# The second block's down projection: plain fp32 on the 64 returned tokens, its two feature halves on the two column halves of the TensorE array

### Which function is being tuned?

```python
def conv_ffn(h, w_up, conv_w, conv_b, w_down):
    a, g = jnp.split(h @ w_up, 2, axis=-1)
    return (a * jax.nn.gelu(dwconv_centred(g, conv_w, conv_b), approximate=False)) @ w_down
...
        x = x + g1 * y
        x = x + g2 * conv_ffn(modulate(rms_norm_2(x, p['norm2']), sh2, sc2), *p['ffn'])
```

### What was edited?

- `ndown` joins `PLAIN`: its weights are no longer split, and TensorE multiplies them in plain fp32. All splitting for it goes: `split_piece` and `split_next("ndown", ...)` on ACT and DVE, `fn_high` on ACT, fn_lo on POOL.
- The convolution's taps, the gelu and fn are made only on the 64 returned tokens (128x64 in place of 128x96); nt and gs stay at 96. All 22 tiles of fn are kept (before: two).
- The stationary operand of `ndown` is now 128 x 64. The half with output features 0 to 511 goes to PSUM partitions 0 to 63, the other to partitions 64 to 127 of the same bank, so the two halves use the two column halves of the array.
- ACT copies the lower 64 partitions of that bank and DVE the upper ones; four transposes of 128 x 128 take the place of eight; the four pairs of outputs are finished in the order 0, 2, 1, 3.
- All units after `na_v` 3 use one ring of 17 slots (0 to 2, then 3 to 8, 15, 16, 9 to 14) and are loaded in the order of use.

```diff
-PLAIN = {"na_q", "na_o", "nup"}
+PLAIN = {"na_q", "na_o", "nup", "ndown"}
...
-NARROW = FT // 2
-NARROW_SLOTS = [0, 1, 2, 12, 13]
-LAST_RING = [15, 16, 9, 10, 11, 14]
+LATE_RING = [3, 4, 5, 6, 7, 8, 15, 16, 9, 10, 11, 12, 13, 14]
...
-LOAD_AFTER = {("nup", i): ("ndown", j) for j, i in enumerate([3, 4, 11, 13, 15, 17, 19, 21])}
...
+OUT_ORDER = (0, 2, 1, 3)
...
-            for u in LOADS[3:]:
-                load(INDEX[u])
-            for p in range(4):
-                sp.wait_ge(y_done, p + 1)
+            for n in range(3, len(UNITS)):
+                load(n)
+            for j, p in enumerate(OUT_ORDER):
+                sp.wait_ge(y_done, j + 1)
                 sp.dma_start(out[:, 2 * p:2 * p + 2, :], y[:, 2 * p:2 * p + 2, :]).then_inc(y_out, 16)
...
-            for i in range(FT):
-
-                pool.wait_ge(fn_h, i + 1)
-                pool.tensor_tensor(fn_lo[:, i, :], fn[:, i % 2, :], fn_hi[:, i, :].bitcast(F32), ALU.subtract).then_inc(fn_l, 1)
...
-                if i:
-                    fn_high(i - 1)
...
-                if i >= PIECE_FROM:
-                    split_piece(i - PIECE_FROM)
-            fn_high(FT - 1)
-            for i in range(FT // 2):
-                split_next("ndown", i)
...
-            act.activation(yt[:, 0, :], ps[0:T2, 2 * slot("ndown", 0), :], ACT.Copy).then_inc(yt_done, 1)
+            act.activation(yt[0:64, :], ps[0:64, 2 * slot("ndown", 0), :], ACT.Copy).then_inc(yt_done, 1)
...
-                if i > PIECE_FROM:
-                    split_piece(i - 1 - PIECE_FROM)
...
-                own, tmp = rows(gc[:, b, :], QUERY_COLS), rows(gt[:, b, :], QUERY_COLS)
-                tap = lambda x: gs[:, b, :, x:x + QUERY_COLS]
+                own, tmp = rows(gc[:, b, :], OUT_COLS), rows(gt[:, b, :], OUT_COLS)
+                tap = lambda x: gs[:, b, :, returned.start + x:returned.start + x + OUT_COLS]
...
-                if i >= 2:
-
-                    dve.wait_ge(fn_l, i - 1)
-                v_.scalar_tensor_tensor(fn[:, b, :], nt[:, b, 0, :], nshift[:, b, 0:1], gl[:, b, :], ALU.add, ALU.mult).then_inc(fn_done, 1)
-            split_piece(FT - 1 - PIECE_FROM)
-            for i in range(FT // 2):
-                split_next("ndown", i)
+                v_.scalar_tensor_tensor(rows(fn[:, i, :], OUT_COLS), rows(nt[:, b, 0, :], QUERY_COLS)[:, :, returned], nshift[:, b, 0:1],
+                                        rows(gl[:, b, :], OUT_COLS), ALU.add, ALU.mult).then_inc(fn_done, 1)
             dve.wait_ge(*done("ndown", FT // 2 - 1))
-            v_.tensor_copy(yt[:, 1, :], ps[0:T2, 2 * slot("ndown", 0) + 1, :]).then_inc(yt_done, 1)
...
+            v_.tensor_copy(yt[64:P, :], ps[64:P, 2 * slot("ndown", 0), :]).then_inc(yt_done, 1)
+            for p in OUT_ORDER:
+                dve.wait_ge(yt_ps, p % 2 + 1)
...
             for i in range(FT // 2):
-                w_h, w_l = weights("ndown", i)
+                w, _ = weights("ndown", i)
                 for k in (2 * i, 2 * i + 1):
-                    pe.wait_ge(fn_l, k + 1)
+                    pe.wait_ge(fn_done, k + 1)
                     for half in range(2):
-                        w = slice(D * (k - 2 * i) + 512 * half, D * (k - 2 * i) + 512 * half + 512)
-                        last = product(ps[0:T2, 2 * slot("ndown", 0) + half, :], fn_hi[:, k, :], fn_lo[:, k, :], w_h[:, w], w_l[:, w],
-                                       k == 0, k == FT - 1)
+                        at = D * (k - 2 * i) + 512 * half
+                        last = mm(ps[64 * half:64 * half + 64, 2 * slot("ndown", 0), :], fn[:, k, :], w[:, at:at + 512],
+                                  start=k == 0, stop=k == FT - 1, skip_group_check=True)
                 last.then_inc(pe_done, 1)
 
             pe.wait_ge(yt_done, 2)
-            for half in range(2):
-                for c in range(4):
-                    last = nc.tensor.transpose(ps[:, 4 + half, T2 * c:T2 * c + T2], yt[:, half, P * c:P * c + P], ident[0:T2, 0:T2])
-                last.then_inc(yt_ps, 1)
+            for c in range(4):
+                last = nc.tensor.transpose(ps[:, 4 + c // 2, P * c:P * c + P], yt[:, P * c:P * c + P], ident)
+                if c % 2:
+                    last.then_inc(yt_ps, 1)
```

More of the change, by code:

```diff
@@ L112 @@
 RAW_SLOTS, WIDE_SLOTS, LATE_SLOTS, ALL_SLOTS, HALF, QUARTER, STATS_AT, WARM = 3, 9, 15, 17, 1024, 512, 5, 6
-NARROW = FT // 2
-NARROW_SLOTS = [0, 1, 2, 12, 13]
-LAST_RING = [15, 16, 9, 10, 11, 14]
+LATE_RING = [3, 4, 5, 6, 7, 8, 15, 16, 9, 10, 11, 12, 13, 14]
 SLOT, SLOT_BEFORE, SLOT_USE = [], [], []
[L117 to L125, removed]
+_last, _uses = {}, {}
+_from = INDEX["na_v", 3] + 1
+_ring = [(_from + _j) % RAW_SLOTS for _j in range(RAW_SLOTS)] + LATE_RING
+for _n in range(len(UNITS)):
+    _s = _n % RAW_SLOTS if _n < _from else _ring[(_n - _from) % len(_ring)]
     SLOT.append(_s)
@@ L130 @@
     _last[_s] = _n
-PIECE_FROM, PIECE = FT - 12, 512
-PIECES_MORE = 12 - 3
-LOAD_AFTER = {("nup", i): ("ndown", j) for j, i in enumerate([3, 4, 11, 13, 15, 17, 19, 21])}
-LOADS = []
-for _u in UNITS:
-    LOADS += [u for u in (_u, LOAD_AFTER.get(_u)) if u and u not in LOADS]
 def unit_cols(name, i):
@@ L322, in program @@
         gs = place("gs", G + 12864, [P, 2, GRID_H, QUERY_COLS + 2])
[L323 to L329, removed]
+        gc = place("gc", G + 13088, [P, 2, TOUT])
+        gt = place("gt", G + 13280, [P, 2, TOUT])
+        gl = place("gl", G + 13472, [P, 2, TOUT])
+        fn = place("fn", G + 5376, [P, FT, TOUT])
+        yt = place("yt", G + 9600, [P, 512])
         y = place("y", G + 15776, [P, KT, TOUT])
@@ L403, in program @@
             "ns_ps", "ns_max", "ns_exp", "ns_rden", "ns_norm", "np_ps", "np_sb", "no_ps", "no_sb"))
-        hf_done, nt_done, gs_zero, gs_done, gc_step, gl_done, fn_done, fn_h, fn_l, yt_done, yt_ps = (sem(n) for n in (
-            "hf_done", "nt_done", "gs_zero", "gs_done", "gc_step", "gl_done", "fn_done", "fn_h", "fn_l", "yt_done", "yt_ps"))
+        hf_done, nt_done, gs_zero, gs_done, gc_step, gl_done, fn_done, yt_done, yt_ps = (sem(n) for n in (
+            "hf_done", "nt_done", "gs_zero", "gs_done", "gc_step", "gl_done", "fn_done", "yt_done", "yt_ps"))
         y_done, y_out = sem("y_done"), sem("y_out")
@@ L947, in _ @@
             act.wait_ge(gs_zero, 1)
[L949 to L961, removed]
             for i in range(FT):
@@ L999, in split @@
                 j, cols = ORDINAL[n], unit_cols(name, i)
-                dve.wait_ge(w_hi, j + 1 + PIECES_MORE * (name == "ndown"))
+                dve.wait_ge(w_hi, j + 1)
                 low(wlo[j % SPLIT_SLOTS][:, 0:cols], raw[SLOT[n]][:, 0:cols], whi[j % SPLIT_SLOTS][:, 0:cols]).then_inc(w_lo, 1)
@@ L1442, in _ @@
                     add_square("n", k, acc_n[:, :], sq_n[:, k % 2, :])
[L1445 to L1452, removed]
+            returned = slice(FIRST_OUT - FIRST_QUERY, FIRST_OUT - FIRST_QUERY + OUT_COLS)
             v_.memset(gs[:, :, :, :], 0.0).then_inc(gs_zero, 1)
@@ L1476, in _ @@
                     dve.wait_ge(gc_step, 5 * i + 1 + 2 * j)
-                    v_.scalar_tensor_tensor(tmp, tap(x), vcol(V_CW + FT * x + i), rows(cst[:, mask:mask + T2], QUERY_COLS),
+                    v_.scalar_tensor_tensor(tmp, tap(x), vcol(V_CW + FT * x + i), rows(cst[:, mask:mask + T2], QUERY_COLS)[:, :, returned],
                                             ALU.mult, ALU.mult).then_inc(gc_step, 1)
@@ L1482, in _ @@
                 dve.wait_ge(nt_done, 2 * i + 2)
-                if i >= 2:
-                    dve.wait_ge(fn_l, i - 1)
-                v_.scalar_tensor_tensor(fn[:, b, :], nt[:, b, 0, :], nshift[:, b, 0:1], gl[:, b, :], ALU.add, ALU.mult).then_inc(fn_done, 1)
-            split_piece(FT - 1 - PIECE_FROM)
-            for i in range(FT // 2):
-                split_next("ndown", i)
+                v_.scalar_tensor_tensor(rows(fn[:, i, :], OUT_COLS), rows(nt[:, b, 0, :], QUERY_COLS)[:, :, returned], nshift[:, b, 0:1],
+                                        rows(gl[:, b, :], OUT_COLS), ALU.add, ALU.mult).then_inc(fn_done, 1)
             dve.wait_ge(*done("ndown", FT // 2 - 1))
-            v_.tensor_copy(yt[:, 1, :], ps[0:T2, 2 * slot("ndown", 0) + 1, :]).then_inc(yt_done, 1)
-            returned = slice(FIRST_OUT - FIRST_QUERY, FIRST_OUT - FIRST_QUERY + OUT_COLS)
-            for p in range(4):
-                dve.wait_ge(yt_ps, p // 2 + 1)
+            v_.tensor_copy(yt[64:P, :], ps[64:P, 2 * slot("ndown", 0), :]).then_inc(yt_done, 1)
+            for p in OUT_ORDER:
+                dve.wait_ge(yt_ps, p % 2 + 1)
                 for k in (2 * p, 2 * p + 1):
@@ L1497, in _ @@
                     last = v_.scalar_tensor_tensor(rows(y[:, k, :], OUT_COLS),
-                                                   rows(ps[:, 4 + k // 4, T2 * c:T2 * c + T2], QUERY_COLS)[:, :, returned],
+                                                   rows(ps[:, 4 + c // 2, P * c + TOUT * (k // 4):P * c + TOUT * (k // 4) + TOUT], OUT_COLS),
```

### Where does the old version spend its time?

How to read it: one execution, slowest core, us unless ns; L and a number is a source line. 1 busy time by engine, 2 the same in 40 slices (tenths; PEclk the granted TensorE clock), 3 DMA queues, 4 the chain that set the end, 5 groups by cost and what they waited for, 6 DMA issues and landing times.

```text
span 828.9 us, 14820 instructions; the slowest of 8 cores (821.0 to 828.9 us)
## 1 busy us (share of the span) xinstructions
PE 805.8 (97%) x6190; PEld 767.4 (93%) x6190; DVE 540.4 (65%) x837; ACT 396.4 (48%) x595; POOL 136.3 (16%) x138
## 2 busy tenths in 40 slices
PE   6999999999999999999999999999999989999997
PEld 5899999999999999999999999999899867999975
DVE  3655776554677656768877778874744645467775
ACT  4756454555855544454444544554332246223463
POOL 0000000000721000124446431126211000011100
PEclk8999999999999999999999999999999999999999
DMA  8843323334357664467777688762787159996940
GB/s 213 310 153 109 145 104 133 121 138 145 125 203 219 227 215 149 183 229 247 253 234 229 219 246 279 251 228 53 253 267 266 53 164 337 336 317 233 334 161 13
DMA packets 28691, 167.76 MB, mean 202 GB/s; under 512 B 3184, under 2 KB 3824, under 8 KB 12528
## 3 DMA queue, kind: packets, MB, share of 16 engines
q1 hardware_dynamic: 20160, 135.51, 48.0%
q10 hardware_dynamic: 4896, 16.62, 6.3%
q0 software_dynamic: 3568, 14.68, 5.5%
HBM read 166.54 MB, written 0.26 MB: 201 GB/s over the span
## 4 chain that ended last, share of the span: by engine, by line
PE 81%; DMA 9%; POOL 4%; issue 2%; DVE 2%; ACT 1%; ACTq 0%; DVEq 0%; POOLq 0%
PE ps L1510 20%; PE ps L1511 20%; PE ps L1512 20%; PE ps L1563 11%; DMA own_w<-w_mod 6%; POOL tab L542 2%; PE ps L1684 1%; DMA tab<-rpb 1%; PE ps L1707 1%; DVE own_junk L1382 1%; DMA vec<-vec 1%; POOL hm_lo L513 1%; DMA memT<-memT 1%; PE ps L1925 1%; PE ps L1764 1%
## 5 line engine op out<-in xcount | busy, mean ns | idle before, releaser
L994 DVE TENSOR_TENSOR w_lo<-w_raw,w_hi 128x2048 fp32r<-128x2048 f32 (+3 forms) x110 | 224.5, 2042 | 101.1 <-ACT w_hi L571 91.1
L571 ACT ACTIVATE w_hi<-w_raw 128x2048 fp32r<-128x2048 f32 (+1 forms) x92 | 173.9, 1890 | 95.5 <-PE ps L1512 82.5
L1511 PE MATMUL ps<-xf_lo,w_hi 128*128 128x256 f32 x352 | 99.5, 283 | 0.0
L1512 PE MATMUL ps<-xf_hi,w_lo 128*128 128x256 f32 x352 | 99.4, 283 | 0.0
L1510 PE MATMUL ps<-xf_hi,w_hi 128*128 128x256 f32 x352 | 99.0, 281 | 0.4 <-DVE ft L1276 0.4
L1563 PE MATMUL ps<-hf,w_raw 128*128 128x98 f32 x704 | 78.9, 275 | 0.0
L1563 PEld LDWEIGHTS ps<-hf,w_raw 128*128 128x128 f32 x704 | 78.8, 192 | 0.0
L1510 PE MATMUL ps<-xg_hi,w_hi 128*128 128x256 f32 (+1 forms) x256 | 74.2, 290 | 0.0
L1511 PE MATMUL ps<-xg_lo,w_hi 128*128 128x256 f32 (+1 forms) x256 | 73.8, 288 | 0.0
L1512 PE MATMUL ps<-xg_hi,w_lo 128*128 128x256 f32 (+1 forms) x256 | 73.5, 287 | 0.0
L1510 PEld LDWEIGHTS ps<-xf_hi,w_hi 128*128 128x128 f32 x352 | 66.8, 190 | 0.6 <-issue 0.6
(11 more groups left out here) (345 smaller groups left out, 2104.8 us busy)
## 6 DMA issues: line engine op xcount, KB each, us to landing
w_raw<-w SPq DMA_DIRECT2D x121, 1024.0 KB, 6.6
wm<-w_mod ACTq DMA_DIRECT2D x27, 512.0 KB, 5.5
own_w<-w_mod POOLq DMA_DIRECT2D x21, 512.0 KB, 5.8
w_raw<-w SPq DMA_DIRECT2D x4, 768.0 KB, 6.1
tab<-rpb POOLq DMA_DIRECT2D x1, 1536.0 KB, 12.2
xall<-xall ACTq DMA_DIRECT2D x5, 256.0 KB, 11.2
cst<-cst SPq DMA_DIRECT2D x1, 1188.0 KB, 17.6
x<-x SPq DMA_DIRECT2D x1, 1088.0 KB, 21.6
```

What stands on the lines that cost most here:

```text
L571: act.activation(whi[j % SPLIT_SLOTS][:, 0:cols], raw[SLOT[n]][:, 0:cols], ACT.Copy).then_inc(w_hi, 1)
L994: return v_.tensor_tensor(to, full, high.bitcast(F32), ALU.subtract)
L1511: mm(o, w_h, x_l, start=False, stop=False, **kw)
L1512: return mm(o, w_l, x_h, start=False, stop=last, **kw)
```

### What were the times without the change?

| | |
|---|---|
| runs, device us of the slowest core | median 831.33 of 3 (831.22 to 862.88) |
| the profiled execution's own time | 830.88 us |
| its span on the slowest core (core 0) | 828.9 us (the eight: 821.0 to 828.9) |
| PE (TensorE matmul) busy | 805.8 us, 97% |
| DVE / ACT / POOL busy | 540.4 / 396.4 / 136.3 us |
| HBM read | 166.54 MB, 201 GB/s over the span |

### What was expected?

TensorE's matmul stream in `ndown` was taken as the bound: 830.88 - 11.6 (matmuls) - 0.2 (tail) = 819.1 us, and 819.5 as the median of runs, 0.45 above the profiled one. Range 817.5 to 838.5, own range 818 to 822.

### Faster or slower?

The kernel now needs 1.4% less time.

The changed kernel takes 820.51 us (median of 4 runs, 820.41 to 821.01), forecast 819.5. The ratio of its runs to the runs of before on the same chip is 0.9863, 95% interval 0.9844 to 0.9883: 1.4% faster, which is within the 2% that the text ahead counts as no change. Its profiled execution took 821.01 us, with a span of 819.2 us on core 5. All ratios leave out executions in which some cores ran at a lower granted clock, as in one of the changed kernel's of 884.56 us.

What follows compares the result with a forecast made beforehand.

Steps and rivals of the forecast that it cites:

- The path: TensorE's stream in `ndown` sets the time, 30.74 us before; the change is worth what it does to that stream.
- The pair step: In `ndown`, two calls on different column halves run together, 0.43 us a pair, 44 pairs, so the stage takes 19.1 us.
- the sum: Whole kernel: 830.88 us less 11.6 for the `ndown` matmuls and 0.2 for the tail, 819.1 us.
- What goes for nothing: Dropped `ndown` splits and narrower taps, gelu and fn: TensorE waited for none of it, so costed at nothing.
- Weights: Loads for `nup` and `ndown`: last unit lands at 793.5 us, used at 810, so no cost.
- The tail: After `ndown`: y waits for two transposes instead of four, 0.2 us saved; first y 0.4 us behind the first transpose.
- The rival of bare weight loads: In `ndown`, pairs run side by side but each load stands between matmuls: stage 24.0 us, kernel 824.4, chance 0.06.
- The rule of Part 3: Skill's overlap rule for `ndown`: would make loads bare and halves in turn, stage 47.7 us, kernel 848.1, chance 0.03.
- The estimate of 23.8 us: For `ndown`, from the skill's measured speedup of 2.38 for three column tiles, two tiles at the same share of the ideal.
- The rival in turn: In `ndown`, one column half can't start while the other streams: stage 38.0 us, kernel 838.4; chance 0.13, shared with a halved clock.

Runs made afterwards that it cites:

- e1: Changed kernel with both feature halves of `ndown` on the same column half of the array, the same 88 matmuls; ratio 1.009 to the kernel before.
- a0: The changed kernel run once more, unedited, beside the next experiments; ratio 0.9868 to the kernel before.
- e4: Changed kernel with the convolution's taps, masks and gelu on all 96 tokens again, only fn cut to 64; ratio 0.9862 to the kernel before.
- e6: Changed kernel with a late weight ring of 11 slots in place of 17; one run of 820.91 us.
- e5: Changed kernel with a late weight ring of 6 slots in place of 17; one run of 825.17 us.
- e9: Changed kernel with `na_q` and `na_o` in column halves, and the first 8 of 16 calls of each `nup` unit; ratio 0.9815 to the kernel before.
- e12: Changed kernel with `na_q`, `na_o` and every other whole `nup` unit in column halves; ratio 0.9761 to the kernel before.
- e8: Changed kernel with every plain unit of `na_q`, `na_o` and `nup` in column halves too, twice the instructions; ratio 0.9821 to the kernel before.
- e11: Changed kernel with `na_q`, `na_o` and two of every three whole `nup` units in column halves; ratio 0.9703 to the kernel before, median 807.09 us.

### Why was the prediction right?

- *The path.* PE without a break in `nup` and `ndown`, so the time follows TensorE's stream there. Shown: e1 changes nothing but that stream and moves the time by what the stage grows (the ratios of e1 and a0 differ by 0.0222, 18.5 us of 831.33; the stage grows by 18.9).
- *The pair step.* Taken as 0.43 us; measured 0.430. The stage was forecast at 19.1 us and is 19.10, 11.64 less than before (11.6 in the sum). That the halves pair was inferred from the attention scores on row halves, and holds. The second digit is in part luck: the rows gave 0.42 (full array) to 0.47 (row halves), so 18.7 to 20.9 us, and the working doesn't single out 0.43. The 0.61 us taken for a record is a mean over longer ones; the median record of that form lasts 0.592 us, and with it rows 7 give (1.88 - 0.592) / 3 = 0.429, the step that the halves keep.
- *What goes for nothing.* The splits were off the path: TensorE has next to no idle time in the stage before, and none after. The narrowing is shown to be worth nothing by e4. DVE's timeline on core 5 has the last fn at 798.0 us, 3.1 us behind the start of `ndown` and long before the last tile:

```profile
797.75 0.28 DVE L1436 SCALAR_TENSOR_TENSOR fn<-nt,nshift,gl 128x64 f32<-128x64 f32 x1 [0.42 <-ACT gl L945]
```

- *Weights.* They ended before `ndown` (0 GB/s in its window). The forecast had them at 793.5 on core 0's clock, at 305 GB/s; on core 5, whose `nup` begins 1.9 us later, they ended at some 789, as the stream went at 332 GB/s to begin with. e6 shows that even eleven slots are enough; the stalls begin somewhere between six (e5) and eleven. For six I expected the last unit 3.5 us late and the stage at 22 to 24 us; on the slowest core the unit starts 4.0 us late, and the stage is 23.1 to 24.4 on the eight.
- *The tail.* Mis-sized: y begins 815.32 - 814.85 = 0.47 us behind the first transpose, not 0.4, since the wider transposes are slower (a record of 0.286 us instead of 0.253); 0.12 us saved (from 0.59), not 0.2.
- *A term that was not in the sum.* The change from whole columns to halves between `nup` and `ndown`: by e9 and e12 it costs some 0.16 us. The last start in `nup` and the first in `ndown` stand 0.205 us apart in the trace, where before they stood 0.056 apart.

The rival of bare weight loads is out: 88 loads of 0.137 us stand in 6.2 us beside the matmuls. The rule of Part 3 in TensorE: Matmul & The Clock Gate of the Trainium skill (a weight load overlaps matmuls in flight only when the row group differs) does not hold here for column halves: all 88 share the 128 rows, and e8's 704 pairs of loads keep a step of 0.085 us where whole blocks needed 0.112. The estimate of 23.8 us from the speedup for three column tiles in the same part of the Trainium skill was 4.7 us too long. The rival in turn is what e1 shows when the halves are taken away, at 37.98 us for the 38.0 forecast.

Measured against the profiled executions, the kernel went from 830.88 to 821.01 us, 9.9 less and not 11.8. The last stages gave what was forecast: from the first `nup` matmul to the end of the span core 0 took 828.9 - 714.1 = 114.8 us before, core 5 takes 819.2 - 716.0 = 103.2, which is 11.6 less (11.8 in the sum). What is missing is the start of `nup`, 1.9 us later on the slowest core. The profiled execution of before was one of the quickest: of the 22 executions of that kernel that the ratios of the experiments count, 17 took 832 to 834 us. So the ratio of the runs, 0.9863, is the better measure: 11.4 us of 831.33, 9.7 to 13.0 by its interval. What makes the start of `nup` vary stays open.

### What carries over to other kernels?

Where a stationary operand has 64 columns, put two such products on the two column halves: in plain fp32 they stream at once, at the step of one (0.430 us for 512 columns), and their weight loads pair too; a partner four instructions away did as well as one two away. Price a new form by the nearest row of the same kind (here two row halves) and keep the other bound in the range until it has run. After a stage has been halved, look at what fed it: here weights, which were not held back, and after that the instructions themselves, which were.

### What did the runs show of the hardware?

- Halving a stationary block of 128 columns makes plain fp32 with 98 moving columns faster, 0.085 us in place of 0.112, at twice the instructions (e8).
- TensorE can run out of instructions: at 64 matmul instructions in 2.87 us, with the DMA engines full of weights, it stood still for 14.6 us of 79; with 54 per unit on the mean (e11), which takes 3.1 us, it did not.
- A change between whole columns and column halves costs about 0.16 us (e9 against e12).
- Left open: whether e11 could go below its 68.5 us of `nup`. The weight stream ran there at 331 GB/s and a DMA share of 1.00, so it may be the next bound; that was not tried. The fetch stands as near: in e8 the packets, of 127 matmuls each, landed 7.2 us apart on the mean, and e11 uses one in 68.5 x 127 / 1184 = 7.3 us (an estimate from the two traces).

```profile
712.40:781.00 68.60, 68.48 (x1192) 66.69 (x1190) 41.67 (x174) 17.53 (x47) 0.00 (x0) 1.00 1.00 331
```
